# A diffusion backbone on one core: the router and the first expert's preparation rebuilt

## What was changed

The logits are made token-major at once: for each k-tile pair, as soon as it is modulated, `hT` is the stationary operand and the 8 router columns move, so the turn of the logits goes. The turns of `xT` for the residual are put between those products. The rank's 9 products become 6. Router weights and bias are fetched at the start of the program into a place of their own, and the bias is broadcast to all partitions. The row of the final norm is fetched later. Several groups of small VectorE operations become one operation each with broadcast operands. The weights of the tokens' two experts are worked out after the job list instead of before the rank. The rests of `htok` 0 are made ahead of the rank. ScalarE gets an early Sigmoid operation; two of the six `xtok` copies go to VectorE. The `warm` products and some waits ahead of the gathers are gone. The rests of the first three weight pieces go from VectorE to GpSimd.

```diff
+HTOK_BANK = (0, 1, 4, 5, 6, 7)
...
-            b = begin("logit", use=6)
-            pe.wait_ge(*at("h2_ready", DEPTH - 1))
-            pe.wait_ge(*at("h_odd", DEPTH - 1, 1, 3))
-            pe.wait_ge(*at("router_in"))
-            for k in range(KD):
-                last = mm(b[0:NE, 0:T], wrt[:, k, :], hT[:, k, :], k == 0, k == KD - 1)
-            last.then_inc(*E.fill("logit"))
...
-            turn_tokens(range(1))
-            b = begin("logit_turned", use=6)
-            for j in range(3):
-                last = pe.transpose(b[:, j * NE:(j + 1) * NE], lgT[0:NE, j * P:(j + 1) * P], ident[0:NE, 0:NE])
-            last.then_inc(*E.fill("logit_turned"))
-            turn_tokens(range(1, 3))
-            b = begin("rank", use=6)
+            for j, half in ((0, 0), (0, 1), (1, 0)):
+                turn_x(j, half)
+            pe.wait_ge(*at("router_in"))
+            logit = begin("logit", use=2)
+            for g in range(4):
+                if g < 3:
+                    turn_x(*((1, 1), (2, 0), (2, 1))[g])
+                pe.wait_ge(*at("h_odd", DEPTH - 1, 1, g))
+                pe.wait_ge(*h2_pair(g))
+                for k in (2 * g, 2 * g + 1):
+                    for j in range(3):
+                        last = mm(logit[:, j * NE:(j + 1) * NE], hT[:, k, j * P:(j + 1) * P], wrt[:, k, :],
+                                  k + j == 0, k == KD - 1 and j == 2)
+            last.then_inc(*E.fill("logit"))
+            turn_tokens(range(3))
+            b = begin("rank", use=2)
             pe.wait_ge(*at("chosen_ready"))
             ch = rt[:, 0:24]
-            for j in range(3):
-                for i in range(j + 1):
-                    mm(b[:, j * NE:(j + 1) * NE], before if i == j else ones, ch[:, i * NE:(i + 1) * NE], i == 0, i == j)
+            mm(b[:, 0:24], before, ch, True, False)
+            mm(b[:, 8:24], ones, ch[:, 0:16], False, False)
+            mm(b[:, 16:24], ones, ch[:, 0:8], False, False)
             for i in range(3):
-                last = mm(b[:, 24:32], ones, ch[:, i * NE:(i + 1) * NE], i == 0, i == 2)
+                last = mm(b[:, 24:32], ones, ch[:, i * NE:(i + 1) * NE], False, i == 2)
             last.then_inc(*E.fill("rank"))
-            turn_tokens(range(3, 6))
-
-            for m in range(4):
-                pe.wait_ge(*at(f"bank_free{m}", *prev_job[m]))
-            pe.wait_ge(*at("fdown_done", 0))
             s = lambda name: sem(name).h
             pe.sem_inc(s("e_used"), E_PARTS)
-            warm(2)
+            turn_tokens(range(3, 6))
+            pe.wait_ge(*drained("norm_row", DEPTH - 1, 1))
...
             act.dma_start(second, dram["tables"][:, n_first:ncols]).then_inc(*E.up("second_in", by=16))
+            act.dma_start(wrt, dram["w_router"][0].rearrange("(k p) e -> p k e", p=P)).then_inc(*E.up("router_in", by=16))
+            act.dma_start(brt, dram["b_router"].broadcast_to([P, NE])).then_inc(*E.up("router_in", by=16))
...
+                if l == DEPTH - 1:
+                    a(stat[:, 95:96], eps[1e-6], ACT.Sigmoid)
                 act.wait_ge(*at("modA_ready", l, 1))
                 modulate(l, 1)
...
-            act.dma_start(fin_row, dram["final_norm"].rearrange("(o d) -> o d", o=1).broadcast_to([P, DM]))\
-                .then_inc(*E.up("fin_row_in", by=16))
-            act.dma_start(wrt, dram["w_router"][0].rearrange("(k p) e -> p k e", p=P)).then_inc(*E.up("router_in", by=16))
-            act.dma_start(brt[0:NE, 0:1], dram["b_router"].rearrange("o e -> e o")).then_inc(*E.up("router_in", by=16))
...
+            tt(group(R_LG, 3), bank("logit")[:, 0:24].rearrange("p (j e) -> p j e", e=NE),
+               brt.rearrange("p (j e) -> p j e", j=1).broadcast_to([P, 3, NE]), A).then_inc(*E.read("logit"))
...
-            for j in range(3):
-                for i in range(2):
-                    ts(rt[:, R_OH + 24 * i + 8 * j:R_OH + 24 * i + 8 * j + 8], code8,
-                              rt[:, R_IF + 8 * j + i:R_IF + 8 * j + i + 1], None, ALU.is_equal).then_inc(*E.step())
+            for i in range(2):
+                tt(group(R_OH + 24 * i, 3), code8.rearrange("p (j e) -> p j e", j=1).broadcast_to([P, 3, NE]),
+                   group(R_IF, 3)[:, :, i:i + 1].broadcast_to([P, 3, NE]), ALU.is_equal).then_inc(*E.step())
...
+            token_rests(range(1))
             dve.wait_ge(*filled("rank"))
...
+            select_slots(lambda at_: slice(at_, at_ + 1)).then_inc(s("e_sel"), 1)
+            token_rests(range(1, 6))
...
-            e_rests(0, 0, E_AHEAD)
+            dve.wait_ge(s("e_rest"), E_AHEAD)
...
             pool.memset(yacc, 0.0).then_inc(*E.up("zeroed", "yacc"))
+            for n in range(E_AHEAD):
+                e_rest(pool, lambda name: sem(name).h, e_raw, e_w, 0, n)
```

More of the change, by code:

```diff
@@ L282, in build @@
         assert ffn_at + (KF + 6) * T <= used["tok"][0] and used["kk"][1] - used["z"][0] >= KF * T
-        assert o <= TOTAL, o
+        ROUTER = TOTAL - 64 - NE
+        assert o <= ROUTER, o
+        wrt = cut("wrt", ROUTER, 64).rearrange("p (k e) -> p k e", k=KD)
+        brt = cut("brt", ROUTER + 64, NE)
         at_ = lambda name: used[name][0]
@@ L313, in build @@
         rt_i = rt[:, 560:600].bitcast(I32)
-        wrt = cut("wrt", o, 64).rearrange("p (k e) -> p k e", k=KD); o += 64
-        brt = cut("brt", o, 8); o += 8
         yacc = cut("yacc", used["hT"][0], 3 * DM).rearrange("p (j d) -> p j d", j=3)
@@ L321, in build @@
         e_w = [[p[:, 0, :] for p in parts(f"e_w{i}", DM, 1, o + 2 * i * DM, o + (2 * i + 1) * DM)] for i in range(E_PARTS)]
-        assert o + 2 * E_PARTS * DM <= TOTAL
+        assert o + 2 * E_PARTS * DM <= ROUTER
         def tab(name):
@@ L610, in norm_sum @@
             def norm_sum(l, which):
-                b = begin("norm", l, which)
+                last_norm = (l, which) == (DEPTH - 1, 1)
+                b = begin("norm", l, which, use=2 if last_norm else None)
                 summands = [0, 2, 4, 6, 7]
@@ L621, in norm_sum @@
                 spare = b
-                b = begin("norm_row", l, which)
+                b = begin("norm_row", l, which, use=3 if last_norm else None)
                 filler(psum[7], 2)
@@ L991, in _ @@
                 norm_sum(l, 1)
-                if l == DEPTH - 1:
-                    for j in range(3):
[L994 to L998, removed]
                 if l % 2 == 0:
@@ L1015, in _, with turn_x @@
                         used_for(m, "fdown", l, m)
-            b = begin("logit", use=6)
-            pe.wait_ge(*at("h2_ready", DEPTH - 1))
-            pe.wait_ge(*at("h_odd", DEPTH - 1, 1, 3))
-            pe.wait_ge(*at("router_in"))
-            for k in range(KD):
-                last = mm(b[0:NE, 0:T], wrt[:, k, :], hT[:, k, :], k == 0, k == KD - 1)
-            last.then_inc(*E.fill("logit"))
+            def turn_x(j, half):
+                b = begin("xtok", j, half, use=(4 + 2 * j + half) % 8)
+                for k in range(4):
+                    last = transpose(b[:, k * P:(k + 1) * P], xT[:, 4 * half + k, j * P:(j + 1) * P])
+                last.then_inc(*E.fill("xtok", j, half))
             def turn_tokens(ks):
                 for k in ks:
-                    b = begin("htok", k, use=None if k < 4 else k)
+                    b = begin("htok", k, use=HTOK_BANK[k])
                     for i in range(4):
@@ L1032, in turn_tokens @@
                     last.then_inc(*E.fill("htok", k))
-            def warm(n):
-                for _ in range(n * FILL):
-                    mm(psum[7][:, 0:P], ident, ident, True, True)
-            turn_tokens(range(1))
-            b = begin("logit_turned", use=6)
-            for j in range(3):
-                last = pe.transpose(b[:, j * NE:(j + 1) * NE], lgT[0:NE, j * P:(j + 1) * P], ident[0:NE, 0:NE])
-            last.then_inc(*E.fill("logit_turned"))
-            turn_tokens(range(1, 3))
@@ L1045, in _, with h2_pair @@
-            b = begin("rank", use=6)
+            def h2_pair(g):
+                return sem("h2_ready").h, marks.get(("h_even", DEPTH - 1, 1, g), 1)
+            for j, half in ((0, 0), (0, 1), (1, 0)):
[11 more added lines that the diff above has]
+                                  k + j == 0, k == KD - 1 and j == 2)
@@ L1288, in modulate @@
                         ins.then_inc(*E.up("h2_ready" if which else "h_ready", l))
+                        marks["h_even", l, which, g] = marks["h2_ready" if which else "h_ready", l]
                         if which == 0 or l % 2 == 0:
@@ L1505, in _ @@
             act.wait_ge(*filled("xtok", 2, 1))
-            for j in range(3):
+            for j in range(2):
                 for half in range(2):
-                    act.wait_ge(*filled("xtok", j, half))
                     a(xtok[:, j, half * 512:(half + 1) * 512], bank("xtok", j, half)[:, :], ACT.Copy)\
                         .then_inc(*E.read("xtok", j, half))
-            act.dma_start(fin_row, dram["final_norm"].rearrange("(o d) -> o d", o=1).broadcast_to([P, DM]))\
```

(68 more changed lines are left out.)

## The computation

```python
def moe_swiglu(h, w_router, b_router, w_gate, w_up, w_down):
    t = h.reshape(bsz * t_len, dm)
    logits = (t @ w_router).astype(jnp.float32) + b_router.astype(jnp.float32)
    top_v, top_i = lax.top_k(logits, TOP_K)
    top_p = jax.nn.softmax(top_v, axis=-1)
    comb = jnp.sum(jax.nn.one_hot(top_i, N_EXPERTS, dtype=jnp.float32) * top_p[..., None], axis=1)
    y = jnp.zeros_like(t)
    for e in range(N_EXPERTS):
        y = y + comb[:, e:e + 1].astype(t.dtype) * swiglu(t, w_gate[e], w_up[e], w_down[e])
    return y.reshape(bsz, t_len, dm)

def trunk_layer(x, mod, s0, n_rows, lp, ffn):
    ...
    x = x + g1 * (merged @ lp["w_o"])
    h = rmsnorm(x, lp["norm2"]) * (1 + sc2) + sh2
    x = x + g2 * ffn(h)
```

## Where the time went without the edit

| quantity | value |
|---|---|
| median of 3 runs | 1977.55 us (1976.17 to 1981.03) |
| the profiled execution's own time | 1987.14 us |
| its span in the profile | 1985.3 us |
| TensorE busy | 1824.0 us (92%) |
| VectorE busy | 1101.7 us (55%) |
| ScalarE busy | 884.8 us (45%) |
| GpSimd busy | 506.3 us (26%) |
| chain that ended last: TensorE, VectorE, issue, ScalarE, DMA | 77%, 12%, 4%, 3%, 2% |
| data moved | 315.30 MB, mean 159 GB/s |

### Its profile

One profiled execution on the slowest core, in us unless ns is written; L12 is line 12 of the kernel. 1 busy time (PEld: TensorE's weight loads), 2 busy tenths in 40 slices (PEclk: granted clock), 3 DMA queues, 4 the chain that ended last, 5 costly groups with the idle time before them and its releaser, 6 DMA issues.

```text
span 1985.3 us, 41063 instructions
## 1 busy us (share of the span) xinstructions
PE 1824.0 (92%) x16663; PEld 1644.4 (83%) x16663; DVE 1101.7 (55%) x1617; ACT 884.8 (45%) x1322; POOL 506.3 (26%) x385
## 2 busy tenths in 40 slices
PE   4998879899999999989979889999799999999996
PEld 3996868787899999989877887879588888888885
DVE  0465678543231111035657875332488888889887
ACT  2445242232343333343532314323367677767765
POOL 0570000243356666656300004425000000000000
PEclk7999989999999999989989899999699999999998
DMA  9347232232434444424542002322678888898880
GB/s 305 110 126 226 68 107 74 84 106 91 132 87 126 126 127 146 139 70 131 173 156 77 5 4 81 116 92 86 220 262 288 299 294 304 300 323 294 287 279 32
DMA packets 225173, 315.30 MB, mean 159 GB/s; under 512 B 15615, under 2 KB 169605, under 8 KB 224901
## 3 DMA queue, kind: packets, MB, share of 16 engines
q1 hardware_dynamic: 217856, 306.22, 47.6%
q10 hardware_dynamic: 7172, 6.97, 1.3%
HBM read 311.05 MB, written 2.10 MB: 158 GB/s over the span
## 4 chain that ended last, share of the span: by engine, by line
PE 77%; DVE 12%; issue 4%; ACT 3%; DMA 2%; ACTq 1%; DVEq 0%; POOL 0%; SPq 0%
PE bank L578 75%; DVE e_w_rest L186 2%; PE bank L575 2%; DMA ring<-in_w_ada 2%; DVE S L1843 1%; ACT e_w_rounded L1541 1%; DVE hT L1625 1%; DVE hT L1619 1%; DVE cvT L1746 1%; DVE ey_rest L2120 1%; ACTq L1172 1%; DMA rows<-in_gn_b 0%; DVE U L1873 0%; DVE St L1895 0%; DVE yT L1967 0%
## 5 line engine op out<-in xcount | busy, mean ns | idle before, releaser
L2197 POOL TENSOR_TENSOR weights_rest<-ring,weights_rounded 128x512 fp32r<-128x512 f32 x344 | 464.0, 1351 | 531.8 <-ACT weights_rounded L1256 530.8
L186 DVE TENSOR_TENSOR e_w_rest<-e_raw,e_w_rounded 128x1024 fp32r<-128x1024 f32 (+1 forms) x327 | 354.3, 1132 | 76.6 <-ACT e_w_rounded L1541 74.3
L1256 ACT ACTIVATE weights_rounded<-ring 128x512 fp32r<-128x512 f32 x344 | 215.7, 630 | 368.8 <-PE bank L578 359.8
L1541 ACT ACTIVATE e_w_rounded<-e_raw 128x1024 fp32r<-128x1024 f32 (+1 forms) x327 | 314.0, 989 | 81.3 <-PE bank L578 79.4
L578 PE MATMUL bank<-h_rounded,weights_rounded 128*128 128x384 f32 x688 | 231.2, 336 | 5.0 <-DVE h_rest L1655 2.7
L578 PE MATMUL bank<-h_rounded,weights_rest 128*128 128x384 f32 x688 | 229.9, 334 | 0.0
L578 PE MATMUL bank<-h_rest,weights_rounded 128*128 128x384 f32 x688 | 229.9, 334 | 0.0
L578 PE MATMUL bank<-e_w_rounded,hG_rounded 128*128 128x512 f32 (+1 forms) x432 | 165.2, 382 | 3.9 <-DVE e_w_rest L186 2.5
L578 PE MATMUL bank<-e_w_rest,hG_rounded 128*128 128x512 f32 (+1 forms) x432 | 162.6, 376 | 0.0
L578 PE MATMUL bank<-e_w_rounded,hG_rest 128*128 128x512 f32 (+1 forms) x432 | 162.0, 375 | 0.0
L578 PE MATMUL bank<-hg_rounded,weights_rounded 128*128 128x384 f32 x384 | 144.1, 375 | 9.3 <-DVE yT L1980 4.8
(11 more groups left out here) (325 smaller groups left out, 3528.9 us busy)
## 6 DMA issues: line engine op xcount, KB each, us to landing
ring<-in_w_ada SPq DMA_DIRECT2D x96, 512.0 KB, 6.0
e_raw<-in_moe_w_down SPq DMA_DIRECT2D x90, 512.0 KB, 4.6
ring<-in_w_in SPq DMA_DIRECT2D x88, 512.0 KB, 4.7
e_raw<-in_moe_w_gate SPq DMA_DIRECT2D x72, 512.0 KB, 5.8
e_raw<-in_moe_w_up SPq DMA_DIRECT2D x72, 512.0 KB, 7.0
e_raw<-in_moe_w_gate SPq DMA_DIRECT2D x36, 384.0 KB, 4.1
e_raw<-in_moe_w_up SPq DMA_DIRECT2D x36, 384.0 KB, 4.0
ring<-in_ffn_w_gate SPq DMA_DIRECT2D x22, 512.0 KB, 4.9
```

Of the source, the lines that this page charges most:

```text
L186: eng.tensor_tensor(wl, e_raw[n % E_RAW][:, 0:kn * w], wr.bitcast(F32), ALU.subtract).then_inc(s("e_rest"), 1)
L1256: a(w_parts[n % NSLOT][0], raw, ACT.Copy).then_inc(*E.up("rounded_ready", *key))
L1541: a(e_w[n % E_PARTS][0][:, 0:kn * w], e_raw[n % E_RAW][:, 0:kn * w], ACT.Copy).then_inc(s("e_rounded"), 1)
L2197: pool.tensor_tensor(wl, raw, wr.bitcast(F32), ALU.subtract).then_inc(*E.up("rest_ready", *key))
```

## On the chip

Change in run time: -0.36%.

| | before | changed |
|---|---|---|
| median of 20 runs each | 1979.57 us | 1972.66 us |
| ratio, 95% interval | | 0.9964 (0.9950 to 0.9978) |
| profiled execution, its own time / span | 1987.14 / 1985.3 us | 1971.33 / 1969.1 us |
| TensorE busy | 1824.0 us | 1811.9 us |
| GpSimd busy | 506.3 us | 512.5 us |

The change is worth 6.9 us, 0.36%, where 22 us were forecast. The first profile of before happened to be slower than each of the 20 timed runs, so the two spans (16 us apart) aren't compared as wholes, but stretch by stretch. The stretches are cut at three events: ScalarE's first copy of the modulation columns (`ada`), VectorE's last reciprocal of the second norm, and the first expert product.

The account below looks back on a forecast made before the run. No engine's throughput was taken as the limit, but a serial chain over TensorE, VectorE and ScalarE before the first expert product. Savings of 21.6 us plus about 1, less 0.5 at the start, gave 22 us less: 1955.5 us, range 1949 to 1963.

Parts of the forecast that it names:

- the early fetch of the router's parameters: Program start: the router's small loads, issued there, may add 0.5 us.
- The rests on GpSimd: Before the expert stage: first three rests, about 2.7 us each, 8.1 together, done near 1419 with little stall.
- The prediction's way to a slower kernel: Expert stage: less lead in loaded weights, weight stream at 279 GB/s sets the rate, about 1984 us; slower: chance 0.02.
- Norm to first product: Router's stretch: savings summed to 21.6 us, plus about 1 us for VectorE no longer making the first rests.
- The logits' end: Router logits: bias wait goes, most products run under the modulation; end near 1402 instead of 1413.6, 11.6 us earlier.
- The rank's products: Router's rank: 6 fewer instructions at 0.19 us each, saving 1.1 us.
- the other steps between logits and gathers: Logits' extra turn and merged VectorE operations should give 3 us, the dropped warming products 3.4 us.
- The gathers: Before the expert stage: ran at 0.50 clock; half of the 5 us the upper clock would give was counted.
- TensorE's longer wait for the job list: Before the first expert product: about 1 us was to be gained, as VectorE no longer makes the first rests.

## Review

### Why the prediction was wrong

The prediction said 1955.5 us, 22 us less, in a range of 1949 to 1963 us. The change made the kernel 6.9 us faster (ratio 0.9964, 0.9950 to 0.9978). The direction held, the size did not.

**The main cause: the early fetch of the router's parameters was priced at 0.5 us and cost 7.0 us.** The prediction said that the router's small loads "may add 0.5 us to the start". The 32 KB of router weights go in 1024 rows of 32 bytes on ScalarE's queue, ahead of the state loads: issuing the next load took 2.75 us, where 0.45 were enough behind 128 rows, the state loads 5.05 instead of 1.40, ScalarE's first activation came at 23.5 instead of 16.6 us, and the first modulation columns at 53.1 instead of 46.1. The DMA engines stood at 0.07 busy from 25 to 30 us meanwhile (0.89 before), and the products behind wait for weights, so most of the delay stayed to the end. With the two loads issued in layer 0's feed-forward part instead, the columns came at 45.8 us and the profiled span was 6.3 us shorter; the kernel took 1965.34 us, ratio 0.9943 (0.9923 to 0.9964), an interval that overlaps the changed kernel's. With the same bytes in 128 rows at the start, the first activation came at 18.2 us. The Trainium skill, "DMA: Bandwidth & Descriptors", Rules for kernel authors, advises to coalesce many small transfers into one large one. Here the rows of one 32 KB load were merged, from 1024 to 128, and the trace agrees in direction: the first activation came 5.3 us earlier.

**The rests on GpSimd were priced by their own duration, and not by what they do to VectorE.** The prediction had them done near 1419 "with little stall", and no product did wait for a rest: they ended at 1418.0, ahead of the first product at 1421.7. What it missed is that they hold up VectorE's job list: three steps of about 0.2 us each took 2.2 to 2.3 us each, one GpSimd rest (2.33 us) apiece. TensorE stood idle for 6.94 us ahead of the first product, against 0.86 before. With the rests back on VectorE those steps took 0.2 us and the stretch from norm to first expert product fell from 29.5 to 25.3 us, though VectorE then had 3.5 us of rests to make itself; the kernel's time, 1970.29 us, ratio 0.9961 (0.9946 to 0.9976), is too close to the changed kernel's to show it. With the rests on VectorE and the late loads together it took 1962.53 us, ratio 0.9925 (0.9908 to 0.9941), clear of the changed kernel's interval. The Trainium skill, "SBUF — State Buffer", Who interferes with whom, says that VectorE and GpSimd share a port pair under an exclusive lock, and that a VectorE operation with two inputs in SBUF contends with a GpSimd one that reads SBUF. The scan and the product here have two such inputs, and their 2.23 and 2.25 us agree with that. The two operations ahead of them, with one such input each, were held as well (2.32 us for both).

**The expert loop was taken as unchanged and got 2.3 us longer.** The router's parameters got a place at the end of the memory, so the expert buffers slid down by 72 words. A job took 58.0 instead of 57.7 us in each profile of a kernel with the buffers there. With 72 words of padding, and the two costs above taken out, a job took 57.7 us again. That kernel took 1956.97 us, ratio 0.9894 (0.9869 to 0.9918), where without the padding it was 0.9925 (0.9908 to 0.9941); these intervals overlap, and only the job time shows what the padding does. The prediction's way to a slower kernel, a loop that runs at the weight stream for lack of lead, did not come: TensorE waited for no load in it, and with the buffers at the old addresses the stage took 544.8 us, against 545.1 before, although it began 33.4 instead of 49.5 us behind the norm.

**The gain itself came near the forecast by luck, through terms that were off both ways.** Norm to first product fell by 20.0 us in the profiles (49.5 to 29.5); forecast were 22.6. The logits' end moved 12.2 us earlier (11.6 forecast): it lies 2.1 us behind the last router input, where it was 14.3. The rank's products fell by 1.9 us, not 1.1, and the other steps between logits and gathers by 7.1, not 6.4. The gathers got the upper clock whole (10.68 us at 0.50 granted before, 5.71 at 1.00 after), a gain of 5.0 us where half was counted. Against this stand the 6.1 us of TensorE's longer wait for the job list, where 1 us was to be won.

In sum, the start gave back 7.0 and the loop 2.3 of the 20.0 us, which leaves 10.7 by the profiles against 6.9 by the medians (4 to 10 by the interval). Which runs were profiled makes most of this difference: that of the changed kernel (1971.33 us) lies 1.3 us below its median, and a second one of the kernel before (1981.84 us), with the same start, router's stretch and expert stage as the first within 0.2 us, lies 2.3 us above. What makes runs differ isn't settled. The clock in the router's stretch is one part: five of six profiles with the change had the gathers at 2.87 and 2.84 us, the sixth at 5.36 and 5.32, and there the stretch took 33.4 us where the same code had taken 25.2. The stretch ahead of the last norm, which the change doesn't touch, varied between 1337.6 and 1344.6 us over eight profiles. How often each comes was not measured.

### What to carry to other kernels

An early load isn't free because its bytes are few: count its rows, and see what stands ahead of it and behind it on that queue and whether a stream waits for that engine. When work moves to an engine that is idle, look at what its neighbour does in the same microseconds; here VectorE's shortest operations were stretched to nearly the length of a GpSimd instruction (0.2 to 2.2 us beside 2.33). Where a new buffer moves others, time the loops that read them, and cut two profiles at common events before their totals are compared.

### What the runs showed of the hardware

- 1024 rows of 32 bytes on ScalarE's queue, behind a 1.7 MB load, stretched the issue of the loads behind them: the next took 2.75 us and the two after it 5.05 together, where they took 0.45 and 1.72 behind 128 rows of 256 bytes. The same 1024 rows at 676 us, with no such load ahead, were followed by an issue of 0.59 us.
- GpSimd took 2.33 us for a 128x1024 rest, and three steps of VectorE on 8 to 16 columns took 2.2 to 2.3 us each beside it, 0.2 without it.
- With the expert weights' buffers, the moving operand, shifted by 288 bytes, one group of 128x512 products took 395 instead of 391 ns on average, and a job 58.0 instead of 57.7 us; at the old address it was 391 ns and 57.7 us again.
- The same code got 0.84 of the clock in one run and 0.56 in another, and the stretch took 25.2 and 33.4 us.
